# Layer ends of a two-block transformer kernel: another order of products, tile update and weight splits

**Profile.** The page is one execution under the profiler, slowest core; times in us unless marked ns, Lnnn a source line. Parts: engine busy times, 40 slices in busy tenths (PEclk is TensorE's granted clock), DMA queues, the critical chain, the costliest instruction groups (busy, mean ns, idle before and its releaser), DMA issues.

```text
span 1867.3 us, 30390 instructions
## 1 busy us (share of the span) xinstructions
PE 1808.0 (97%) x11077; PEld 1565.7 (84%) x11077; DVE 1246.9 (67%) x1695; ACT 1081.7 (58%) x1556; POOL 89.3 (5%) x81
## 2 busy tenths in 40 slices
PE   6999999999999989999999999999999999999998
PEld 3997779788788779799989899988789998978997
DVE  5677666899989857665567665556475556756554
ACT  6646565678788657654454554455454445765443
POOL 2000000100000000100010100010110001000000
PEclk8999999999999999999999999999899999999999
DMA  8655753499999943455555565544355555336562
GB/s 337 142 172 194 258 175 132 136 346 373 339 350 372 349 140 120 138 194 190 187 169 193 179 194 190 187 159 149 125 181 183 191 189 180 127 124 191 183 191 77
DMA packets 104328, 373.67 MB, mean 200 GB/s; under 512 B 12968, under 2 KB 13552, under 8 KB 104226
## 3 DMA queue, kind: packets, MB, share of 16 engines
q1 hardware_dynamic: 101010, 362.29, 56.7%
q0 software_dynamic: 3216, 9.97, 2.3%
HBM read 369.06 MB, written 3.15 MB: 199 GB/s over the span
## 4 chain that ended last, share of the span: by engine, by line
PE 87%; DVE 5%; ACT 5%; issue 1%; DMA 1%; POOL 0%; SPq 0%; DVEq 0%; POOLq 0%; ACTq 0%
PE work L1423 53%; PE acc L1423 32%; DVE s_wlo L777 2%; ACT s_whi L770 2%; PE work L1432 1%; ACT s_xth L969 1%; DMA s_raw<-in_weights 1%; ACT s_xf L1186 1%; DVE s_xtl L2305 0%; POOL s_rs L827 0%; ACT s_arena L945 0%; DVE s_arena L2548 0%; ACT s_xf L1029 0%; POOL s_wlo L777 0%; DVE s_h L2294 0%
## 5 line engine op out<-in xcount | busy, mean ns | idle before, releaser
L777 DVE TENSOR_TENSOR s_wlo<-s_raw,s_whi 128x1024 fp32r<-128x1024 f32 x666 | 801.8, 1226 | 404.4 <-ACT s_whi L770 402.6
L770 ACT CAST s_whi<-s_raw 128x1024 fp32r<-128x1024 f32 x684 | 702.0, 1049 | 451.6 <-PE work L1423 292.9
L1423 PE MATMUL work<-s_xth,s_whi 128*128 128x256 f32 x1664 | 477.0, 287 | 5.5 <-DVE s_wlo L777 4.9
L1423 PE MATMUL work<-s_xtl,s_whi 128*128 128x256 f32 x1664 | 472.9, 284 | 0.0
L1423 PE MATMUL work<-s_xth,s_wlo 128*128 128x256 f32 x1664 | 472.8, 284 | 0.0
L1423 PEld LDWEIGHTS work<-s_xth,s_whi 128*128 128x128 f32 x1664 | 321.1, 193 | 12.5 <-issue 10.5
L1423 PEld LDWEIGHTS work<-s_xtl,s_whi 128*128 128x128 f32 x1664 | 321.3, 193 | 1.3 <-issue 0.2
L1423 PEld LDWEIGHTS work<-s_xth,s_wlo 128*128 128x128 f32 x1664 | 321.2, 193 | 0.0
L1423 PE MATMUL acc<-s_whi,s_oth 128*128 128x512 f32 x768 | 301.3, 392 | 3.1 <-DVE s_otl L2251 3.1
L1423 PE MATMUL acc<-s_wlo,s_oth 128*128 128x512 f32 x768 | 299.9, 391 | 0.0
L1423 PE MATMUL acc<-s_whi,s_otl 128*128 128x512 f32 x768 | 299.5, 390 | 0.0
(11 more groups left out here) (332 smaller groups left out, 1673.2 us busy)
## 6 DMA issues: line engine op xcount, KB each, us to landing
s_raw<-in_weights SPq DMA_DIRECT2D x684, 512.0 KB, 4.3
s_gb<-in_brow POOLq DMA_DIRECT2D x12, 512.0 KB, 5.0
bias_rows<-s_arena POOLq DMA_DIRECT2D x1, 2048.0 KB, 46.8
s_h<-in_x SPq DMA_DIRECT2D x1, 1024.0 KB, 11.8
s_arena<-bias_rows POOLq DMA_DIRECT2D x2, 512.0 KB, 7.8
out<-s_h SPq DMA_DIRECT2D x2, 512.0 KB, 2.8
s_cst<-in_cst SPq DMA_DIRECT2D x1, 900.0 KB
s_arena<-bias_rows POOLq DMA_DIRECT2D x2, 256.0 KB, 5.7
```

The lines of the kernel that those rows point to most:

```text
L770: act.copy(whi[:, k % SPL, :], raw[:, k % RAW, :]).then_inc(hi_made, 1)
L777: eng.tensor_tensor(wlo[:, k % SPL, :], raw[:, k % RAW, :], whi[:, k % SPL, :].bitcast(F32), ALU.subtract)\
L1423: return pe.matmul(o, lhs, rhs, start=start, stop=stop, **kw)
```

**Timings so far.**

- median of 3 runs: 1876.9 us (1871.3 to 1879.25)
- the profiled execution: 1869.03 us, span 1867.3 us
- granted TensorE clock, mean: 0.988 of full
- TensorE matmul (PE) busy: 1808.0 us, 97%
- VectorE (DVE) busy: 1246.9 us, 67%
- ScalarE (ACT) busy: 1081.7 us, 58%
- GpSimd (POOL) busy: 89.3 us, 5%
- chain that ended last: PE 87%, DVE 5%, ACT 5%, issue 1%, DMA 1%
- `make_lo` on DVE (L777): 666 times, 1226 ns each
- `make_hi` on ACT (L770): 684 times, 1049 ns each
- `x_hi_quad` (L969) in the chain: 1%

**Computes.**

```python
def second_block(x, norm_gains, ...):
    h = x
    for i in range(DEPTH_2):                       # 4 layers
        kind, j = i % N_MIXERS, i // N_MIXERS      # 0 stick breaking, 1 short convolution, 2 GLA
        xn = rms_norm_2(h, norm_gains[i, 0])
        if kind == 0:
            m = stick_breaking_mixer(xn, sb_w_qkv[j], sb_w_o[j])
        elif kind == 1:
            m = short_conv_mixer(xn, conv_w_in[j], conv_w[j], conv_w_out[j])
        else:
            m = gla_mixer(xn, ...)
        h = h + rms_norm_2(m, norm_gains[i, 1])
        f = squared_relu_mlp(rms_norm_2(h, norm_gains[i, 2]), ffn_w_up[i], ffn_w_down[i])
        h = h + rms_norm_2(f, norm_gains[i, 3])
    return h

def rms_norm_2(x, gain):
    y = x * lax.rsqrt(jnp.mean(x * x, axis=-1, keepdims=True) + RMS_EPS) * gain
    return y

def squared_relu_mlp(xn, w_up, w_down):
    return jnp.square(jax.nn.relu(xn @ w_up)) @ w_down
```

**Modification.** GpSimd makes one low weight part at a layer end (tile k+1 of the next step) instead of two. VectorE updates tile 1 of H ahead of the low parts of weight tiles k+2 and k+3, and makes both of them. TensorE takes, for tile 0, first the high by high products of weight tiles 0 and 1, then their low input parts, then tiles 2 and 3, with the low weight parts of 0 and 1 between those; the low weight parts of 2 and 3 follow behind tile 1's first products. The signal of the high input part, `xh_ready`, now comes twice in each quad and takes the place of `x_hi` there.

```diff
--- before.py
+++ after.py
@@ -843,8 +843,7 @@
                 if s.name == "post" and s.arg != ("ffn", 3):
                     inv_sqrt(1)
                     lo_wait(pool, s.k)
-                    for k in (s.k + 1, s.k + 2):
-                        make_lo(k, eng=pool)
+                    make_lo(s.k + 1, eng=pool)
                     n -= 1
                 for _ in range(n):
                     inv_sqrt({"dtok": 8, "dnorm": 8}.get(s.name, 1))
@@ -961,17 +960,14 @@
                 act.copy(xs_parts(OTh, t, 6), XS[:, t, 768:896]).then_inc(xs_hi, 1)
 
             def x_hi_quad(norm, q):
-                nonlocal nx
                 t, half = divmod(q, 2)
                 full_wait(act, norms[norm].quads[q])
                 for c in range(4):
                     ch = 4 * half + c
                     ins = act.activation(XTh[:, ch, t * P:t * P + P], v4(norms[norm].quads[q])[:, c, :], ACT.Copy,
                                          scale=COLP[:, R_PRE + 8 * (norm - 2) + ch:][:, 0:1])
-                    if c == 1:
+                    if c % 2:
                         ins.then_inc(xh_ready, 1)
-                ins.then_inc(x_hi, 1)
-                nx += 1
 
             def h_wait():
 
@@ -1401,6 +1397,10 @@
                 else:
                     pe.wait_ge(xt_ready, nxt - 3 + 2 * t + j // 2)
 
+            def xh_wait(j, t):
+
+                pe.wait_ge(xh_ready, 2 * (nxt - 4 + 2 * t) + j + 1)
+
             def norm_tr(norm, t):
                 nonlocal nh
                 for half in range(2):
@@ -1470,24 +1470,33 @@
 
                 if skew:
                     begin(us[0])
-                    for j in range(4):
+                    for j in range(2):
                         pe.wait_ge(hi_made, k + j + 1)
+                        xh_wait(j, 0)
+                        part(0, j, 0, 0, start=True)
+                    for j in range(2):
                         x_wait(j, 0)
-                        part(0, j, 0, 0, start=True)
                         part(0, j, 1, 0)
-                    for j in range(4):
-                        tile_ready(k + j)
-                        ins = part(0, j, 0, 1, stop=True)
-                    fin(ins, us[0])
+                    for j in (2, 3):
+                        pe.wait_ge(hi_made, k + j + 1)
+                        xh_wait(j, 0)
+                        part(0, j, 0, 0)
+                        x_wait(j, 0)
+                        part(0, j, 1, 0)
+                        if j == 2:
+                            for i in range(2):
+                                tile_ready(k + i)
+                                part(0, i, 0, 1)
                     norm_tr(skew, 1)
                     begin(us[1])
                     for j in range(2):
-                        if j == 0:
-                            pe.wait_ge(xh_ready, nxt - 1)
-                        else:
-                            x_wait(0, 1)
+                        xh_wait(j, 1)
                         part(1, j, 0, 0, start=True)
                         part(1, j, 0, 1)
+                    tile_ready(k + 2)
+                    part(0, 2, 0, 1)
+                    tile_ready(k + 3)
+                    fin(part(0, 3, 0, 1, stop=True), us[0])
                     for j in range(2):
                         x_wait(j, 1)
                         part(1, j, 1, 0).then_inc(used, 1)
@@ -2195,7 +2204,7 @@
 
         @block.vector
         def _(dve):
-            chain = n_a2d = n_d2a = n_d2p = n_hi = nx = nvar = nacc = ngb = nz = nh = nsq = 0
+            chain = n_a2d = n_d2a = n_d2p = n_hi = nx = nxh = nvar = nacc = ngb = nz = nh = nsq = 0
             cc_units, pre_units, delta = {}, {}, {}
             first_block = scale_req = None
             SCALED = ("sq", "sk", "gq", "gk", "cc")
@@ -2296,10 +2305,10 @@
                     nh += 1
 
             def x_lo_quad(norm, q):
-                nonlocal nx
+                nonlocal nxh
                 t, half = divmod(q, 2)
-                nx += 1
-                dve.wait_ge(x_hi, nx)
+                nxh += 2
+                dve.wait_ge(xh_ready, nxh)
                 for c in range(4):
                     ch = 4 * half + c
                     ins = dve.scalar_tensor_tensor(XTl[:, ch, t * P:t * P + P], v4(norms[norm].quads[q])[:, c, :],
@@ -2924,14 +2933,14 @@
                         n = norm_of(a)
                         split.upto(s.k + 1)
                         x_lo_quad(n, 0)
-                        split.next += 2
+                        split.next += 1
                         second_half(1)
                         x_lo_quad(n, 1)
                         variance(1)
                         first_half(1)
-                        lo_wait(dve, s.k + 2)
+                        rescaled(1)
+                        lo_wait(dve, s.k + 1)
                         split.upto(s.k + 4)
-                        rescaled(1)
                         for q in (2, 3):
                             x_lo_quad(n, q)
                     nacc += 1
```

**After the run.** Run time went down by 0.68%.

The changed kernel takes 1859.64 us (median of 14 runs, 1856.4 to 1868.16) against 1875.73 us (14 runs, 1868.6 to 1879.25) for the kernel before. The ratio is 0.9932, 95% interval 0.9919 to 0.9945: 12.8 us faster, 10.3 to 15.2. Forecast were 6.6 us. The times of either kernel lie in two groups, 6 to 8 us apart, and the median falls into the upper group for the kernel before and into the lower one for the changed kernel, so the medians differ by 16.1 us, while the means (1873.91 and 1861.08 us) differ by 12.8.

The account below looks back on a forecast made before the run. TensorE was taken as nearly always busy at the seven layer ends, so only its small gaps could be won. Four FFN ends (4.8 us), three mixer ends (1.5) and the entry (0.3) sum to 6.6 us: 1870.3 us, range 1864 to 1877.

Parts of the forecast that it names:

- TensorE loses 1.8 us at each layer end, and about 1.1 to 1.2 us of it come back.: At the seven rewritten layer ends: TensorE's stretch loses 1.8 us; about 1.1 us per end is won, 1.2 into an FFN.
- The update of tile 1 comes 1.7 us earlier.: At the end near 1,062 us: with one part on GpSimd and the update first, it ends near 1067.6, 1.7 us earlier.
- Four ends into an FFN give 1.2 us each, 4.8 us.: At the four ends into an FFN, where TensorE then works through: 1.2 us won each, 4.8 us.
- Three ends into a mixer give only 0.5 us each, 1.5 us: At three ends into a mixer: next unit waits for a low weight part, whose chain moves some 0.5 us; 1.5 us.
- The entry may give 0.3 us: Entry into the second block's first layer: only TensorE's order and the signals change, which may give 0.3 us.
- Slower, if VectorE becomes the limit with one low part more per end.: Seven ends: VectorE, with 1.2 us more each, delays tile 1's low input parts; 1 us lost per end, 1884 us.

**Why the prediction was wrong.**

The main cause of the 12.8 us: at each of seven layer ends the update of tile 1 of H, on which TensorE's transposes wait, comes 1.75 us earlier, and TensorE keeps four products back that fill the wait behind them, 1.08 to 1.17 us per end, 7.8 us in all; and at an eighth place, the entry into the second block's first layer, the new order of TensorE's products wins 3.3 us. With the old order put back at that entry alone the ratio to the kernel before was 0.9958 in place of 0.9932, and all seven ends kept their gain. The two halves of the change at the ends gain only together: TensorE's order alone measured 1.0007 (0.9991 to 1.0023), VectorE's and GpSimd's part alone 1.0078 (1.0057 to 1.0099).

Point by point:

- *TensorE loses 1.8 us at each layer end, and about 1.1 to 1.2 us of it come back.* Right. The stretch from the last accumulation to the last products went from 10.24 to 9.17 us.
- *The update of tile 1 comes 1.7 us earlier.* Right: 1.75 us. In the changed kernel with GpSimd's second low part given back, 0.85 us of it went; the rest is the low part that VectorE no longer makes in front. VectorE's variance, an operation on 128x1, took 1.04 us beside GpSimd's second part and 0.22 us without it, and with the second part given back it took 1.07 us and ended within 0.02 us of that part. The Trainium skill, page "SBUF — State Buffer", section "SBUF: two separate sides", says that a VectorE operation with two SBUF inputs and a GpSimd operation that reads SBUF take one port pair in turn, and that the one that comes second is blocked until the first has ended. The trace agrees: in the kernel before, too, the short operation ended (1066.30 us) when the long one did (1066.28 us).
- *Four ends into an FFN give 1.2 us each, 4.8 us.* Right: 1.08 to 1.17 us, 4.5 us.
- *Three ends into a mixer give only 0.5 us each, 1.5 us, since the next unit waits for a low weight part whose chain hardly moves.* This step failed in size: 1.08 to 1.09 us each, 3.3 us. The chain runs over VectorE's split of tile 1, a small reciprocal, an eviction and a cast on ScalarE. With the update 1.75 us earlier and one more low part behind it (VectorE had stood idle there for 1.54 us), the split ends 1.1 us earlier, and each later link followed at the same distance; the low weight part moved by 1.1 us too.
- *The entry may give 0.3 us, since only TensorE's order changes there.* This step failed most, and with it the sum: 3.3 us were measured. It was not costed from rows. VectorE is late there with the low input parts, so the first product had stood 3.32 us behind the first transpose; it now stands 1.65 us behind it (1.67 us won). Before, eight products then ran at 0.44 us each in place of 0.227, at the clock's lower level, behind idle times of 4.61 and 1.57 us; with the second idle time gone TensorE was back at full pace behind four products (0.77 us won). And four products moved behind tile 1's first ones filled a wait of the next unit (0.91 us). The Trainium skill, page "TensorE: Matmul & The Clock Gate", Part 1, says that a gate sets TensorE's clock, at 1.2 or 2.4 GHz, by how busy it has been of late. The trace agrees: over the stretch of the entry the granted clock was 0.91 before, with TensorE idle for longer, and 0.95 after.
- *Slower, if VectorE becomes the limit with one low part more per end.* This did not happen: the added part fits where VectorE had waited for tile 1's high parts (1.51 us at an end into an FFN).

So 6.6 us were forecast, and the terms measured 4.5 + 3.3 + 3.3 = 11.1 us, inside the interval of 10.3 to 15.2 us. The profiles differ by 12.6 us, because the one of after had the full clock in the GLA layer (2.3 us) and a start 0.8 us longer. The first is no work of the change: the changed kernel with the old order at the entry has the same code there and took 86.96 us for that stretch, against 86.21 before and 83.90 after. The 11.1 us alone would bring the 1876.9 us, from which the forecast started, to 1865.8 us and not to 1859.64. That start was the median of three runs and stood high: 29 runs of the same kernel had 1870.74 us. This part of the distance is no step of the kernel.

**What to carry to other kernels.**

Where a tile is updated, transposed and used at once, make the engine that updates it do that ahead of work that is wanted only later, and give the matmul engine products to keep back for the wait behind the transposes. The one without the other can lose: one half of this change gained nothing, the other cost 0.8%. When a shared routine is changed, cost every place that calls it from its own rows; in this kernel an order by "what is ready first" gained three times as much at the place where the other engines were latest as at the others.

**What the runs showed of the hardware.**

- With TensorE's new order alone, TensorE stood idle for 1.42 to 1.48 us at each of the seven ends. Behind five of these idle times the granted clock was 1.00, behind the other two 0.86 (an end into a mixer) and 0.87 (one into an FFN), and these two ends lost 2.0 and 1.6 us more than the others of their kind. That the idle time is the cause was not shown.
- In the GLA layer the clock was full up to a group of 32 matmuls of 32 columns each (3.65 us). In two of six profiles it fell there, and the next products of 512 columns started 0.43 us apart in place of 0.23. Behind a second such group and 0.8 us of idle time it fell in five of the six, and the next 32 matmuls took 8.6 to 10.2 us in place of 7.1. This made 3.1 us between two executions of the same code (86.96 and 83.90 us). Why it falls in one execution and not in another is open.
- An operation of VectorE on 128x1 with two inputs in SBUF took 1.04 to 1.07 us beside a GpSimd operation of 2.4 us on 128x1024, and 0.22 us without it.
- The time of one execution follows the mean granted clock: among the 14 runs of the changed kernel 1856.4 us at 0.991, 1857.6 to 1859.8 at 0.989, 1868.0 to 1868.2 at 0.984. Much of the difference can lie ahead of the changed code: the part up to the entry took 641.15 us in the profile of before and 649.92 us in that of the changed kernel with the old order at the entry. A single execution can't show an effect of 3 us; the length of a stretch in the trace can.
